# Side steps of a sample attention regrouped over its ticks, half of its probability copies on another engine, and key-value stores gathered behind the projection

## The edit

In the key-value stage the twelve stores of the prompt's tiles, which went out as each tile was copied, become three stores of all four tiles, and together with the ten stores of the samples' tile they are issued before the second page group; that group waits until all have landed. In sample attention the side steps are moved to other steps k, some joined, and none is left in steps 7 and 8; the copies of the transposed probabilities are made by ScalarE for even chunks and by VectorE for odd ones; and GpSimd's mask of a chunk waits for the norm's reciprocal of that chunk instead of the spread copy of the chunk before.

```diff
--- before.py
+++ after.py
@@ -1679,7 +1679,7 @@
...
     weights = [c.load(f"kv_weights{f}_loaded") for f in range(FT)]
-    stored, late, moved = c.load("kv_stored"), c.load("new_kv_stored"), c.load("window_moved")
+    stored, moved = c.load("kv_stored"), c.load("window_moved")
     tiles = [(t, P if t < 4 else NB * TS) for t in range(5)]
@@ -1713,27 +1713,22 @@
...
             sp.dma_start(d["s_win"][:, 0:WIN - TS, :], d["state_win"][:, TS:, :]).then_inc(*moved.more())
-            for t in range(4):
-                for n, br in of(t):
-                    sp.wait_ge(*(V if n % 2 else A).at("kv", f"copy{n}"))
-                    sp.dma_start(d[("p_cmp", "p_slc", "p_win")[br]][t * P:(t + 1) * P, :], kv[:, t, br, :]).then_inc(
-                        *stored.more())
             sp.wait_ge(*T.at("kv", "mm14"))
...
                     sp.wait_ge(*V.at("kv", "last"))
+                    sp.wait_ge(*A.at("kv", "copy14"))
+                    for br, n in enumerate(("p_cmp", "p_slc", "p_win")):
+                        sp.dma_start(d[n].rearrange("(t p) n -> p t n", p=P), kv[:, 0:4, br, :]).then_inc(*stored.more())
+                    for br, n in enumerate(("s_cmp", "s_slc")):
+                        sp.dma_start(d[n], kv[0:NB * TS, 4, br, :]).then_inc(*stored.more())
+                    for b in range(NB):
+                        sp.dma_start(d["s_win"][b, WIN - TS:, :], kv[b * TS:(b + 1) * TS, 4, 2, :]).then_inc(*stored.more())
                     sp.wait_ge(*T.at("kv", "segments"))
+                    sp.wait_ge(*V.at("kv", "normed4"))
                     sp.wait_ge(*stored.all())
-                if u == 2:
-                    sp.wait_ge(*V.at("kv", "copy13"))
-                    sp.wait_ge(*A.at("kv", "copy14"))
-                    for br, n in enumerate(("s_cmp", "s_slc")):
-                        sp.dma_start(d[n], kv[0:NB * TS, 4, br, :]).then_inc(*late.more())
-                    for b in range(NB):
-                        sp.dma_start(d["s_win"][b, WIN - TS:, :], kv[b * TS:(b + 1) * TS, 4, 2, :]).then_inc(*late.more())
-                    sp.wait_ge(*late.all())
                 if u == 2:
@@ -2362,7 +2357,7 @@
...
 
-        return V.at(seg, f"pt{n}")
+        return V.at(seg, f"pt{n}") if n % 2 else A.at(seg, f"pt{n}")
 
@@ -2455,7 +2450,7 @@
...
             mm.then_inc(*T.step(f"near{j}"))
-        if j < NB and k == 2:
+        if j < NB and k == 1:
             pe.wait_ge(*V.at(seg, f"cprob{j}"))
@@ -2465,12 +2460,12 @@
...
             pe.transpose(near[0:16, 384:512], n16, ident).then_inc(*T.step(f"nturn{j}"))
-        if i >= 1 and k == 8:
+        if i >= 1 and k == 5:
             pe.wait_ge(*V.at(seg, f"oa{i - 1}"))
...
             pe.transpose(aside[0:HD, 0:P], oa, ident).then_inc(*T.step(f"back{i - 1}"))
-        if j < NB and k == 7:
+        if j < NB and k == 6:
             pe.wait_ge(*V.at(seg, f"pct{j}"))
@@ -2490,21 +2485,20 @@
...
                            accum_out=ln[j % 3][:, CMPP:CMPP + 1]).then_inc(*A.step(f"cexp{j}"))
-        if j < NB and k == 1:
             for br, p in enumerate((NEWS, NEWW)):
...
                                accum_out=ln[j % 3][:, p:p + 1]).then_inc(*A.step(f"nexp{j}"))
-        if j < NB and k == 3:
+        if j < NB and k == 1:
             act.wait_ge(*T.at(seg, f"nturn{j}"))
             act.activation(pn[0:16], near[0:16, 384:512], ACT.Copy).then_inc(*A.step(f"pn{j}"))
-        if i >= 1 and k == 4:
+        if i >= 1 and k == 3:
             b = i - 1
...
                                scale=-1.0).then_inc(*A.step(f"w{b}"))
-        if j < NB and k == 8:
+        if j < NB and k == 6:
             act.wait_ge(*T.at(seg, f"npv{j}"))
@@ -2534,7 +2528,7 @@
...
                                    op0=ALU.is_ge, op1=ALU.mult).then_inc(*V.step(f"cprob{j}"))
-        if j < NB and k == 3:
+        if j < NB and k == 2:
             v.wait_ge(*T.at(seg, f"cturn{j}"))
@@ -2546,7 +2540,6 @@
...
             v.tensor_tensor(impa, imp, c.c("forced"), ALU.max).then_inc(*V.step())
-        if j < NB and k == 4:
             v.wait_ge(*V.own())
@@ -2560,11 +2553,11 @@
...
             v.tensor_tensor(x[:, 0:NBLK - 1], x[:, 0:NBLK - 1], step, ALU.add).then_inc(*V.step(f"blocks{j}"))
-        if b >= 0 and k == 2:
+        if b >= 0 and k == 3:
             for z, (lo, hi) in enumerate(((0, NCHK + 1), (NEWW, WINP + 1))):
...
                     *V.step(f"least{b}"))
-        if b >= 0 and k == 5:
+        if b >= 0 and k == 4:
             wt, lw, total = w["w"], w["lw"], w["sum"]
@@ -2580,19 +2573,14 @@
...
             v.wait_ge(*V.own())
-        if b >= 0 and k == 6:
-            wt = w["w"]
-            v.wait_ge(*V.own())
             x = oc[b % 2]
...
             v.tensor_tensor(x, x, wt.unsqueeze(2).to_broadcast([P, PIECES, HD]), ALU.mult).then_inc(*V.step())
-        if b >= 0 and k == 7:
-            x = oc[b % 2]
             v.wait_ge(*V.own())
...
             v.tensor_reduce(oa, x.rearrange("p a n -> p n a"), AX.X, ALU.add).then_inc(*V.step(f"oa{b}"))
-        if b >= 0 and k == 8:
+        if b >= 0 and k == 6:
             v.wait_ge(*T.at(seg, f"back{b}"))
@@ -2650,7 +2638,7 @@
...
                 vector_side(v, i, k)
-                if 0 <= t - 2 < last:
+                if 0 <= t - 2 < last and t % 2:
                     n = t - 2
@@ -2669,8 +2657,7 @@
...
                     g.wait_ge(*V.at(seg, f"n{n - 2}"))
-                if n >= 1:
-                    g.wait_ge(*A.at(seg, f"spread{n - 1}"))
+                    g.wait_ge(*V.at(seg, f"r{n}"))
                 g.tensor_tensor(masks[n % 2].rearrange("p (a n) -> p a n", n=64),
@@ -2717,6 +2704,12 @@
...
                                        *A.step(f"sq{n}"))
+                if 0 <= t - 2 < last and t % 2 == 0:
+                    n = t - 2
+                    act.wait_ge(*T.at(seg, f"turn{n}"))
+                    if n >= 2:
+                        act.wait_ge(*T.at(seg, f"pv{n - 2}"))
+                    act.activation(turned_out(n), turn, ACT.Copy).then_inc(*A.step(f"pt{n}"))
                 if 0 <= t - 1 < last:
```

## The program it belongs to

```python
# key side: one projection, its rows are outputs too (p_* of the prompt, s_* of the samples)
kv_c, kv_s, kv_w = split(rms_norm(h, kv_norm) @ w_kv)
first, second = seg_proj(past_c)                     # all past pages of a sample, compressed
kc, vc = compress_blocks(first, second)
# attention of a sample
p = softmax(q @ kc + bias); o_c = p @ vc             # compressed blocks
idx = top_k(forced | p @ omap, 16)                   # which blocks of 64 tokens are selected
o_s = softmax(q @ rms_norm(k) + bias, only blocks idx) @ v
o_w = softmax(q @ rms_norm(k_win) + bias) @ v_win    # window of 512 tokens
o = gate[0] * o_c + gate[1] * o_s + gate[2] * o_w
```

## The kernel as it stood

| what | value |
| --- | --- |
| time, median of 3 | 2677.64 us (2676.4 to 2681.22) |
| profiled execution: its time, its span | 2681.22 us, 2679.4 us |
| TensorE, VectorE, ScalarE, GpSimd busy, share of the span | 92%, 51%, 32%, 28% |
| 1262 to 1345 us, the first page groups: TensorE busy, DMA | 78.84 us of 83, 267 GB/s |
| 1345 to 1526 us, the other page groups: TensorE busy | 181.00 us of 181 |
| 1860 to 2130 us, sample attention: TensorE, VectorE, ScalarE busy | 267.91, 220.78, 229.25 us of 270 |
| the same stretch: granted clock of TensorE | 1.00 |

### One profiled run, no edit

One profiled execution on the slowest core, in us unless ns is written; L12 is line 12 of the kernel. 1 busy time (PEld: TensorE's weight loads), 2 busy tenths in 40 slices (PEclk: granted clock), 3 DMA queues, 4 the chain that ended last, 5 costly groups with the idle time before them and its releaser, 6 DMA issues. The chain is left out here.

```text
span 2679.4 us, 61514 instructions
## 1 busy us (share of the span) xinstructions
PE 2468.6 (92%) x25232; PEld 1977.3 (74%) x25232; DVE 1363.1 (51%) x2829; ACT 850.4 (32%) x1939; POOL 757.0 (28%) x452
## 2 busy tenths in 40 slices
PE   4999799986899999989999898998999988999998
PEld 2777699964699999954544375555777767999998
DVE  6315665635367772021243425775788815777600
ACT  2204334314121221110111115775888802212210
POOL 0001000110256765300000002773222204767641
PEclk8999899977899999999999987997999999999999
DMA  2111000011212223151898310005878611222221
GB/s 104 47 63 63 8 4 12 28 41 63 82 63 80 84 73 116 58 210 55 301 324 288 123 50 9 1 2 173 254 254 261 209 58 67 83 84 80 93 98 61
DMA packets 109009, 276.47 MB, mean 103 GB/s; under 512 B 13609, under 2 KB 14506, under 8 KB 106730
## 3 DMA queue, kind: packets, MB, share of 16 engines
q1 hardware_dynamic: 108778, 273.19, 29.4%
HBM read 264.42 MB, written 16.97 MB: 105 GB/s over the span
## 5 line engine op out<-in xcount | busy, mean ns | idle before, releaser
L334 PE MATMUL ps<-parts 128*128 128x288 f32 x6144 | 818.4, 295 | 6.3 <-POOL parts L303 6.3
L334 PEld LDWEIGHTS ps<-parts 128*128 128x128 f32 x6144 | 817.3, 188 | 7.2 <-POOL parts L303 7.2
L303 POOL TENSOR_TENSOR parts<-kept,parts 128x1024 fp32r<-128x1024 f32 (+1 forms) x120 | 320.4, 2671 | 119.8 <-ACT parts L298 112.6
L308 POOL TENSOR_TENSOR parts<-kept 128x1024 fp32r<-128x1024 f32 (+1 forms) x92 | 190.8, 2074 | 398.8 <-DMA kept<-in_wall 205.9
L2199 POOL TENSOR_SCALAR mix<-mix 128x128 f32<-128x128 f32 (+3 forms) x128 | 136.7, 1087 | 561.9 <-DVE mix L2173 561.9
L1608 PE MATMUL ps<-mix,kept 128*128 128x512 f32 (+1 forms) x544 | 228.4, 579 | 1.5 <-DMA mix<-in_cmp_pool 1.5
L1608 PEld LDWEIGHTS ps<-mix,kept 128*128 128x128 f32 x544 | 101.2, 194 | 122.2 <-issue 119.7
L1547 DVE TENSOR_TENSOR kept<-kept,ps 128x576 f32<-128x576 f32 x16 | 12.1, 756 | 252.7 <-PE ps L334 252.7
L2674 POOL TENSOR_TENSOR mix<-mix 128x512 f32<-128x512 f32 x64 | 66.9, 1045 | 248.1 <-ACT mix L2698 203.5
L689 PE MATMUL ps<-mix 128*128 128x288 f32 x512 | 126.2, 410 | 2.7 <-DVE mix L494 2.3
L689 PEld LDWEIGHTS ps<-mix 128*128 128x128 f32 x512 | 98.1, 192 | 30.9 <-DVE mix L494 2.8
(11 more groups left out here) (453 smaller groups left out, 4732.6 us busy)
## 6 DMA issues: line engine op xcount, KB each, us to landing
mix<-in_cmp_pool SPq DMA_DIRECT2D x256, 256.0 KB, 5.0
mix<-in_slc_pool SPq DMA_DIRECT2D x192, 256.0 KB, 3.7
kept<-in_wall SPq DMA_DIRECT2D x88, 512.0 KB, 3.2
mix<-in_wall SPq DMA_DIRECT2D x48, 512.0 KB, 3.2
kept<-in_wdown SPq DMA_DIRECT2D x32, 704.0 KB, 4.0
kept<-in_slc_pool SPq DMA_DIRECT2D x64, 256.0 KB, 3.5
out_s_win<-in_state_win SPq DMA_DIRECT2D x1, 8064.0 KB
mix<-in_wkv SPq DMA_DIRECT2D x8, 768.0 KB, 9.2
```

The lines of the kernel that those rows point to most:

```text
L303: return e.tensor_tensor(low.bitcast(F32R), whole, high, ALU.subtract)
L308: e.tensor_tensor(high.bitcast(F32R), whole, c.c("one").to_broadcast([P, whole.shape[1]]), ALU.mult).then_inc(*steps.step())
L334: mm = pe.matmul(out, l[:, f, :].bitcast(F32R), m[:, first + f, a:b].bitcast(F32R), start=first + f == 0 and k == 0, stop=last and f == n ...
```

## On the chip

The edit cost 2.5% of the run time.

| what | value |
| --- | --- |
| time, median of 4 | 2745.31 us (2741.63 to 2747.21); before 2677.67 us |
| ratio | 1.0249, 95% interval 1.0231 to 1.0267 |
| profiled execution: its time, its span | 2739.69 us, 2737.9 us |

A forecast was written before the change was run, and what follows sets the result against it. TensorE, busy 267.9 of 270 us in the long stretch, was taken to bound sample attention, where a late TensorE loses time for good. The sum 17 + 13 + 4 - 5 + 9 = 38 us more gave 2716 us, between 2692 and 2734.

The forecast's parts named there:

- the first wait: Sample attention: compressed-score transposes, moved from step 2 to step 1, wait for VectorE's probabilities, some 2.4 us each, 17 us.
- The output of the sample before: Sample attention: TensorE's transpose waits for VectorE's product and reduction, 1.6 us, somewhat more in odd ticks, 13 us for seven.
- The joined selection: Sample attention: joining the selection steps costs 0.6 us a sample, an estimate, 4 us.
- The credit for copies moved to ScalarE: Sample attention: half the probability copies on ScalarE free VectorE and remove some small waits, 5 us back.
- The stores: Key-value stage: the second page group waits for 3.25 MB of stores to land, so its loads come 9 us later.

## Review

### Why the direction was right and the size wrong

The main cause is the regrouping of the side steps in sample attention. With the stores, the split copies and GpSimd's new wait left in place and only the steps put back, the kernel took 2685.3 us instead of 2745.3: 60 of the 68 us. Regrouped, TensorE meets results that VectorE has not finished: in the profiled execution it idled 44.3 us of sample attention instead of 2.2, and behind such waits it ran at half clock. The other 8 us are the gathered stores, which alone took the kernel from 2678.9 to 2687.2 us.

The prediction failed in two terms of its sum: it put the clock behind a wait at nothing, and it made the first wait too small. A smaller third is a credit that did not come.

- **TensorE asks for a result of the same tick.** The prediction said that the compressed-score transposes, moved one step forward, meet probabilities that VectorE has not finished, 2.4 us a sample and 17 us in all. The mechanism is right: TensorE waited there seven times, and with these transposes alone one step later the time fell by 22 us. The size is wrong: 23.9 us, 3.4 us each. The operation that ends the probabilities took 1.14 us instead of the 0.43 in the trace of before, because GpSimd's mask, released earlier by the change, ran beside it; with the old wait it took 0.42 again, and TensorE waited 4.3 us less. The remaining 2.6 us are read from the trace, and no run takes them out alone: four of the seven waits are 3.6 to 3.7 us and the others 3.0 to 3.2, because ScalarE starts 0.7 us late on the copy that VectorE needs first, in three of the four since it also has the probability copy that it was handed.
- **The clock was left out.** This is the term that the sum lacked altogether. Eight times in the steady part of sample attention, behind a wait, TensorE ran at the lower of its two clocks for some 3.4 us and lost 1.7 us of work, 13.8 us in all; over the whole stage the loss is 17.0 us, 5.6 before, so 11.4 more. The test by itself: three matmuls that nobody reads, put in front of the wait of step 1, kept the granted clock at 1.00 there and cut the 13.8 us to 3.4, and sample attention took 340.5 us in the profile instead of 349.4 with more work to do. The time of the whole kernel, 2737.6 us instead of 2745.3, goes the same way, but the intervals of the two ratios overlap. The Trainium skill, "TensorE: Matmul & The Clock Gate", section "HAM oscillation — how this bites in real kernels", says that a TensorE which idles between bursts finds its clock halved at the next burst and pays that each time anew; this trace agrees, 8 x 1.72 us.
- **The output of the sample before.** The prediction put 13 us on its transpose, which stands in front of VectorE's joined step of product and reduction. Measured: 13.4 us in seven waits, most of them 1.7 and 2.3 us in turn, as with the 1.6 us and somewhat more in odd ticks that were forecast. But the reason was only half seen. The prediction looked at the slot of the transpose; moving that slot one tick later as well did not help (2731.8 us with both transposes later, 2723.0 with the first alone), since the joined step of 4.0 us stands beside 2 us of VectorE's standing work in a tick of 3.74 us, and the next chunk's work is late behind it. Spread over three ticks again, with nothing else undone, it gave 19 us back.
- **The joined selection.** Put at 4 us, an estimate. TensorE's waits for VectorE's copies rose from 1.9 to 5.4 us. Three of them, 3.8 us, stand one tick behind the joined selection and stay when the output is spread again; the other four, 0.4 us each, stand right behind the output's transpose and go with it. So the size is right, as far as the trace shows; no run put the selection back alone.
- **The credit for copies moved to ScalarE.** The prediction took 5 us back. None shows: with the copies split and the old steps the ratio to before is 1.0029 (1.0014 to 1.0045), with the stores alone 1.0042 (1.0027 to 1.0058). VectorE was 19 us less busy in the long stretch, but in the kernel before TensorE had waited for its copies only 1.9 us there, so there was little to win.
- **The stores.** Put at 9 us (the 3.25 MB counted for it leave out 128 KB of the samples' window rows); TensorE waited 9.7 us for the second page group in the changed kernel, and 8 us are left in the time of the kernel with the stores alone. In the pages behind it TensorE is busy throughout, so nothing is won back.

So the sum as predicted, 17 + 13 + 4 - 5 + 9 = 38 us, should have read 24 + 13 + 4 + 0 + 8, and 11 for the clock: 60 us of the 68. The waits alone, at full clock, are not what a late TensorE costs. Two things stay open. The two profiled executions differ by only 58.5 us, and the stages account for that (54.2 us more in sample attention, 10.6 in the page groups, 6.2 less ahead of them); no trace shows where the rest of the 68 us between the medians lies. And the transposes one step later gave 22 us back and the spread output 19, each undone alone; no run undid just these two together, so how the rest of the 60 us splits is not shown.

### What to carry to other kernels

In a pipeline of ticks that one engine fills, look for each moved step at whether its input is made in the same tick, and add up what each helping engine does in one tick: a step of 4 us on VectorE made the tick late at both places that were tried for its reader. Price a wait of TensorE with the clock behind it: in the changed kernel the waits of 3.0 to 3.7 us brought 1.7 us more on top each, and shorter ones some of the time. When one undone part does not give back what its wait showed, look where the wait went before calling it harmless: with the first wait gone, the next one was longer and the half clock stood behind that.

### What was not expected of the hardware

GpSimd's mask made an operation of VectorE that reads the same tile through both inputs, 128 x 255, 1.14 us long instead of 0.42 (and was itself 1.19 us long instead of 1.04). The Trainium skill, "GPSIMD Engine Reference", section "8. Key points", says that GpSimd shares its way to SBUF with VectorE and that instructions with two SBUF inputs contend; this trace agrees with the numbers above. And TensorE's idle time in the middle of a busy stretch was followed by 3.4 us at half clock, while filler work in that same gap kept it at full clock.
